# Sample attention of a hybrid decoder layer: the forget-bias round trip moved to the SyncE queue, the key, value and weight loads reordered behind it, and one key transpose moved ahead

## What was changed

The eight writes of the samples' tails and the nine reads of the samples' bias move from the GpSimd program to the SyncE program; the semaphores are split accordingly (`made_out` to `gain_out` and `bias_out`, `back_in` to `bias_in` and `x_back`). SyncE issues chunk 22 ahead of all keys. The keys and values of samples 0 and 1 come behind the prompt's last bias rows. The reads of the samples' bias come next, when all scores of the prompt are done, with a wait for the first of them to land; then chunks 23 and 25, keys 2 and 3, chunk 24, keys 4. Before, chunk 23 came ahead of keys 2 and 3, and chunks 25 and 24 behind keys 3 and 4. The x rows that the GpSimd program reloads no longer wait for the bias reads, and samples 0 and 1 wait for the bias separately. On VectorE, `keys_turned(2)` moves ahead of `sample_max(1)`.

```diff
@@ -266,7 +266,7 @@
             bias_out bias_in bias_made scores_ps scores_read negmax_made exp_done probs_made PT_ps PT_ev py_ps py_read
             qbd_zero qbd_made KT_made sscores_ps sscores_read snegmax_made sexp_done sprobs_made
             sPT_ps sPT_ev sy_ps sy_read merged tile_merged
-            gain_in brows_in adaF_made back_in made_out G1_in P34_in S_in G3_in op_ps op_sq mo_made x1_made x1_sq u_made h2tok_made h2T_ps h2T_made
+            gain_in brows_in adaF_made x_back gain_out G1_in P34_in S_in G3_in op_ps op_sq mo_made x1_made x1_sq u_made h2tok_made h2T_ps h2T_made
             ssf_ps
             late_in bgu_in slot_made router_ps topmax_made topexp_made chosen_made wtok_made rank_ps wt_ps wt_made
             last_ps moe_zeroed rounds_made 
@@ -429,6 +429,8 @@
             chunk(21)
             eng.wait_ge(s["F_made"], 2)
             eng.dma_start(sbias_d.rearrange("b r n -> (b r) n"), Fs[:, 0:PAST]).then_inc(s["bias_out"], 16)
+            for b in range(DB):
+                eng.dma_start(stail_d[:, b, :], Fs[H * b:H * b + H, PAST:PAST + DS]).then_inc(s["bias_out"], 16)
 
             def cached(b, g, c, in_):
                 for i in range(NPG):
@@ -450,22 +452,29 @@
                     eng.wait_ge(s["sy_ps"], b - 1)
                 cached(b, NPG, cache_v, v_in)
 
-            keys_in(0)
             chunk(22)
-            keys_in(1)
             eng.wait_ge(s["scores_read"], 4)
             bias_rows(8, 12)
-            values_in(0)
-            values_in(1)
             eng.wait_ge(s["scores_read"], 8)
             eng.wait_ge(s["bias_made"], 2)
             bias_rows(12, 16)
+            keys_in(0)
+            keys_in(1)
+            values_in(0)
+            values_in(1)
+            eng.wait_ge(s["bias_out"], 32 + 16 * DB)
+            eng.wait_ge(s["scores_ps"], H)
+            eng.dma_start(Ftail, stail_d.rearrange("r b q -> r (b q)").unsqueeze(1).to_broadcast([H, DS, NS])).then_inc(s["bias_in"], 16)
+            for b in range(DB):
+                eng.dma_start(qT[:, b, 0:PAST], sbias_d[b].unsqueeze(1).to_broadcast([H, DS, PAST])).then_inc(s["bias_in"], 16)
+                if b == 0:
+                    eng.wait_ge(s["bias_in"], 96 + 32)
             chunk(23)
+            chunk(25)
             keys_in(2)
             keys_in(3)
-            chunk(25)
+            chunk(24)
             keys_in(4)
-            chunk(24)
             for b in range(2, DB):
                 values_in(b)
                 if b + 3 < DB:
@@ -598,40 +607,30 @@
             eng.wait_ge(s["adaF_made"], 4)
             for g in range(4):
                 q = 32 * g
-                eng.dma_start(gain_p[:, g, :].unsqueeze(0), adaF[q:q + 1, :, :]).then_inc(s["made_out"], 16)
+                eng.dma_start(gain_p[:, g, :].unsqueeze(0), adaF[q:q + 1, :, :]).then_inc(s["gain_out"], 16)
                 for n in range(2):
                     eng.dma_start(gain_s[:, :, n, g, :], adaF[q + 1:q + NR, n, :].unsqueeze(1).to_broadcast([DB, DS, 512]))\
-                        .then_inc(s["made_out"], 16)
-            eng.wait_ge(s["F_made"], 2)
-            for b in range(DB):
-                eng.dma_start(stail_d[:, b, :], Fs[H * b:H * b + H, PAST:PAST + DS]).then_inc(s["made_out"], 16)
+                        .then_inc(s["gain_out"], 16)
             eng.wait_ge(s["rg_first"], 1)
             eng.memset(Qbd, 0.0).then_inc(s["qbd_zero"], 1)
             eng.wait_ge(s["scores_read"], H)
             eng.tensor_copy(KT[:, 0, :, PAST:PAST + NS], kT[:, :, SP_:T]).then_inc(s["tailk_made"], 1)
-            eng.wait_ge(s["bias_out"], 32)
-            eng.wait_ge(s["made_out"], 192 + 16 * DB)
-            eng.wait_ge(s["scores_ps"], H)
-            eng.dma_start(Ftail, stail_d.rearrange("r b q -> r (b q)").unsqueeze(1).to_broadcast([H, DS, NS])).then_inc(s["back_in"], 16)
-            for b in range(DB):
-                eng.dma_start(qT[:, b, 0:PAST], sbias_d[b].unsqueeze(1).to_broadcast([H, DS, PAST])).then_inc(s["back_in"], 16)
             eng.wait_ge(s["PT_ps"], H)
             eng.tensor_copy(KT[:, 1, :, PAST:PAST + NS], kT[:, :, SP_:T]).then_inc(s["tailk_made"], 1)
             eng.wait_ge(s["tailk_made"], 2)
             eng.wait_ge(s["scores_ps"], H)
-            eng.wait_ge(s["back_in"], 16 * (1 + DB))
             eng.dma_start(x1[:, 0:2 * D].rearrange("p (t n) -> p t n", t=2), x_prompt[0].rearrange("(t p) n -> p t n", p=128))\
-                .then_inc(s["back_in"], 16)
+                .then_inc(s["x_back"], 16)
             for h in range(2):
                 eng.dma_start(x1[64 * h:64 * h + 64, 2 * D:2 * D + 512], x_sample.rearrange("b q (h n) -> h (b q) n", h=2)[h])\
-                    .then_inc(s["back_in"], 16)
+                    .then_inc(s["x_back"], 16)
             def of_prompt(a, z):
                 return gain_p.rearrange("n g c -> (n g c)")[D * (a - 2):D * (z - 2)].unsqueeze(0).to_broadcast([128, D * (z - a)])
 
             def of_sample(c, h):
                 return gain_s.rearrange("b q n g c -> (b q) (n g c)")[:, D * (c - 2) + 512 * h:D * (c - 2) + 512 * h + 512]
 
-            eng.wait_ge(s["made_out"], 192 + 16 * DB)
+            eng.wait_ge(s["gain_out"], 192)
             eng.wait_ge(s["ada_mm"], 12)
             eng.wait_ge(s["out_states"], 96)
             link(eng.memset(tri, 1.0))
@@ -1178,8 +1177,8 @@
                 P, ps = Ss[:, b % 2, :], B[2]
                 if b >= 2:
                     eng.wait_ge(s["sPT_ps"], b - 1)
-                if b == 0:
-                    eng.wait_ge(s["back_in"], 16 * (1 + DB))
+                if b < 2:
+                    eng.wait_ge(s["bias_in"], 96 + 16 + 16 * (DB if b else 1))
                 TTo(P[:, 0:PAST], ps[:, 0:PAST], qT[:, b, 0:PAST], ALU.add).then_inc(s["sscores_read"], 1)
                 TTo(P[:, PAST:PAST + NS], ps[:, PAST:PAST + NS], smask[:, NS - DS - DS * b:2 * NS - DS - DS * b],
                     ALU.add).then_inc(s["sscores_read"], 1)
@@ -1250,8 +1249,8 @@
             sample_max(0)
             gate_tile(2)
             sample_norm(0)
+            keys_turned(2)
             sample_max(1)
-            keys_turned(2)
             eng.wait_ge(s["out_states"], 96)
             for o in range(2):
                 TTo(pair64[:, 64 * o:64 * o + 64], ident[:, 0:64], ident[:, 64:128], ALU.add).then_inc(s["wt_made"], 1)
@@ -1272,7 +1271,7 @@
 
             def residual(t):
                 eng.wait_ge(s["rs_made"], 2 + 2 * t)
-                eng.wait_ge(s["back_in"], 16 * (1 + DB) + 48)
+                eng.wait_ge(s["x_back"], 48)
                 eng.wait_ge(s["mo_made"], 2 * t + 2)
                 for i in (2 * t, 2 * t + 1):
                     STT(piece(x1, i), piece(mixed, i), r1[:, t:t + 1], piece(x1, i), ALU.mult, ALU.add).then_inc(s["x1_made"], 1)
```

## What the kernel has to compute

```python
def trunk_layer(x, c, lw, prev_conv, h0, reset_first, attn_fn):
    ada = jax.nn.silu(c) @ lw['w_ada'] + lw['b_ada']
    sh1, sc1, gt1, sh2, sc2, gt2 = [a[:, None, :] for a in jnp.split(ada, 6, axis=-1)]
    h = rms_norm(x, lw['g_mix_pre']) * (1.0 + sc1) + sh1
    out, st = mixer(h, prev_conv, h0, reset_first, attn_fn, lw)   # w_in, RG-LRU, attention, gates, w_out
    x = x + gt1 * rms_norm(out, lw['g_mix_post'])
    h = rms_norm(x, lw['g_ffn_pre']) * (1.0 + sc2) + sh2
    f = moe(h, lw['w_router'], lw['b_router'], lw['w_gate_up'], lw['b_gate_up'], lw['w_down'], lw['b_down'])
    return x + gt2 * rms_norm(f, lw['g_ffn_post']), st

def fox_sample(q, k, v, logf, cache_k, cache_v, cache_logf, page_table):
    db, ds = q.shape[:2]
    past = page_table.shape[1] * PAGE_SIZE
    k_all = jnp.concatenate([cache_k[page_table].reshape(db, past, N_HEADS, HEAD_DIM), k], axis=1)
    v_all = jnp.concatenate([cache_v[page_table].reshape(db, past, N_HEADS, HEAD_DIM), v], axis=1)
    lf_all = jnp.concatenate([cache_logf[page_table].reshape(db, past, N_HEADS), logf], axis=1)
    ft = jnp.swapaxes(jnp.cumsum(lf_all, axis=1), 1, 2)
    sc = jnp.einsum('bqhd,bkhd->bhqk', q, k_all) * HEAD_DIM ** -0.5
    bias = ft[:, :, past:, None] - ft[:, :, None, :]
    mask = jnp.arange(past + ds)[None, :] <= (past + jnp.arange(ds))[:, None]
    p = jax.nn.softmax(jnp.where(mask, sc + bias, -jnp.inf), axis=-1)
    return jnp.einsum('bhqk,bkhd->bqhd', p, v_all)
```

## Where the time went without the edit

| | |
|---|---|
| time, median of 3 runs | 1350.96 us (1350.82 to 1352.91) |
| profiled execution | 1350.96 us, span 1349.3 us |
| TensorE matmuls busy | 1280.7 us, 95% of the span |
| VectorE / ScalarE / GpSimd busy | 361.6 / 218.8 / 46.7 us |
| chain that ended last | TensorE 72%, DMA 24%, VectorE 2% |
| DMA rate over the span; in the stretch of the experts | 365 GB/s; 426 to 431 GB/s |
| TensorE busy from 280 to 300, 300 to 320, 320 to 340, 340 to 360 us | 20.00, 19.06, 19.67, 19.45 us of 20 |
| DMA rate in the same four stretches | 279, 303, 285, 245 GB/s |
| median time from issue to landing: a `w_out` half (2 MB), a page of values (512 KB), a quarter page of keys (128 KB) | 9.7, 8.7, 7.2 us |
| the 8 reads of the samples' bias (128 KB each), issue to landing | 2.3 to 2.6 us |

### One profiled run, no edit

How to read it: one execution, slowest core, us unless ns; L and a number is a source line. 1 busy time by engine, 2 the same in 40 slices (tenths; PEclk the granted TensorE clock), 3 DMA queues, 4 the chain that set the end, 5 groups by cost and what they waited for, 6 DMA issues and landing times.

```text
span 1349.3 us, 15432 instructions
## 1 busy us (share of the span) xinstructions
PE 1280.7 (95%) x6118; PEld 542.0 (40%) x6118; DVE 361.6 (27%) x757; ACT 218.8 (16%) x500; POOL 46.7 (3%) x95
## 2 busy tenths in 40 slices
PE   5999999999999999999999999999999999999996
PEld 2566466665453333333233233223423323342322
DVE  2541325776552121111212102121210212121122
ACT  2124424422220111011011011101101101110101
POOL 1100003010100000000000000000000000000000
PEclk9899999999999999999999999999999999999999
DMA  9847569589878999999999999999999999999992
GB/s 347 276 145 286 192 244 254 175 250 292 313 297 349 408 395 431 428 427 426 426 428 428 428 427 428 427 426 427 428 428 428 426 428 428 428 428 428 429 426 106
DMA packets 72718, 492.25 MB, mean 365 GB/s; under 512 B 12229, under 2 KB 25405, under 8 KB 44868
## 3 DMA queue, kind: packets, MB, share of 16 engines
q1 hardware_dynamic: 68708, 480.99, 88.0%
q0 software_dynamic: 3936, 10.21, 2.6%
HBM read 485.86 MB, written 5.32 MB: 364 GB/s over the span
## 4 chain that ended last, share of the span: by engine, by line
PE 72%; DMA 24%; DVE 2%; issue 1%; ACT 0%; SPq 0%; DVEq 0%; ACTq 0%
PE bank L1987 23%; DMA ring<-in_w_gate_up_dram 22%; PE bank L2014 10%; PE bank L1682 8%; PE bank L1709 5%; PE bank L1975 4%; PE bank L1945 4%; PE bank L1548 2%; PE bank L1670 2%; PE bank L1821 2%; PE bank L1622 2%; PE bank L1998 2%; DMA ring<-in_w_down_dram 2%; PE bank L1949 1%; PE bank L1796 1%; PE bank L1978 1%
## 5 line engine op out<-in xcount | busy, mean ns | idle before, releaser
L1987 PE MATMUL bank<-ring,hga 128*64 128x512 f32 x1024 | 236.7, 599 | 13.1 <-DMA ring<-in_w_gate_up_dram 13.1
L1987 PE MATMUL bank<-ring,work 128*64 128x512 f32 x992 | 229.5, 599 | 13.0 <-DMA ring<-in_w_gate_up_dram 9.3
L2014 PE MATMUL bank<-ring,work 128*64 128x512 f32 x1024 | 228.8, 597 | 8.6 <-DMA ring<-in_w_down_dram 8.5
L2014 PEld LDWEIGHTS bank<-ring,work 128*64 128x64 f32 x1024 | 73.1, 138 | 159.2 <-issue 140.6
L1987 PEld LDWEIGHTS bank<-ring,hga 128*64 128x64 f32 x1024 | 67.3, 136 | 158.4 <-issue 129.1
L1987 PEld LDWEIGHTS bank<-ring,work 128*64 128x64 f32 x992 | 65.1, 136 | 153.8 <-issue 127.9
L1459 DVE TENSOR_SCALAR work<-bank 128x512 f32<-128x512 f32 x32 | 22.1, 692 | 351.7 <-PE bank L1987 351.7
L1682 PE MATMUL bank<-hga,ring 128*128 128x320 f32 x384 | 108.1, 443 | 2.2 <-DVE hga L963 2.2
L877 ACT ACTIVATE work<-bank 64x512 f32<-64x512 f32 x60 | 35.5, 591 | 335.7 <-PE bank L2014 335.0
L1682 PEld LDWEIGHTS bank<-hga,ring 128*128 128x128 f32 x384 | 74.1, 194 | 36.8 <-issue 6.6
L1471 DVE TENSOR_TENSOR gbT<-gbT,bank 128x512 f32<-128x512 f32 x80 | 55.0, 687 | 115.4 <-PE bank L1975 80.0
(11 more groups left out here) (368 smaller groups left out, 872.1 us busy)
## 6 DMA issues: line engine op xcount, KB each, us to landing
ring<-in_w_gate_up_dram SPq DMA_DIRECT2D x126, 2048.0 KB, 22.3
ring<-in_w_down_dram SPq DMA_DIRECT2D x64, 2048.0 KB, 23.2
ring<-in_w_ada_dram SPq DMA_DIRECT2D x12, 2048.0 KB, 10.3
ring<-in_w_in_dram SPq DMA_DIRECT2D x12, 2048.0 KB, 11.2
ring<-in_cache_k_dram SPq DMA_DIRECT2D x64, 128.0 KB, 7.2
ring<-in_cache_v_dram SPq DMA_DIRECT2D x16, 512.0 KB, 8.7
ring<-in_w_out_dram SPq DMA_DIRECT2D x2, 2048.0 KB, 9.7
out_dram<-tok POOLq DMA_DIRECT2D x2, 1024.0 KB, 8.4
```

The costliest lines, as they stand in the source:

```text
L1987: last = mm(B[x + 2 * q][CAP * h:CAP * h + CAP, :], slots[:, k, CAP * x:CAP * x + CAP], units[k // 2][:, k % 2, 1024 * q + 512 * h:1024 * ...
L2014: last = mm(B[4 + y][CAP * j:CAP * j + CAP, :], actT[:, 4 * y + m, CAP * h:CAP * h + CAP], slot[:, m, 512 * j:512 * j + 512], start=(h == ...
```

## On the chip

Run time went up by 0.77%.

The changed kernel takes 1361.71 us (median of 4 runs, 1360.77 to 1362.64), the kernel before 1350.89 us on the same chip: a ratio of 1.0077, 95% interval 1.006 to 1.0093. It is slower by 10.8 us between the medians and 10.4 us by the ratio, outside the range of the prediction. The profiled execution took 1359.34 us, span 1357.6 us.

The account below looks back on a forecast made before the run. The prediction took TensorE as the bound between about 205 and 345 us. Removing waits of 0.94 + 0.33 = 1.3 us gave 1350.96 - 1.3 = 1349.7 us; it predicted 1349.5 us, between 1346.8 and 1352.0 us.

Parts of the forecast that it names:

- TensorE is the bound: Between about 205 and 345 us TensorE is the bound; the change is worth the TensorE idle time it removes there.
- The waits of 0.94 and 0.33 us: TensorE idle ahead of the values of samples 2 and 3; the first can be gained, the second perhaps, 1.3 us together.
- Most of what it moves has slack.: Most moved work delays nothing: bias reads land 2.3 to 2.6 us after issue, and their first sum waits for TensorE's scores.
- The keys of sample 2 were to land at 282 to 289 us: On the SyncE queue, behind chunk 23 and a half of w_out, with landings of about 10 us; 292 us thought less likely.
- The way to the other side: Keys of sample 2 at 292 us or later delay VectorE's maximum of sample 1; sample loops 2 to 3 us late, 1353.5 us.
- Turning the keys of sample 2 earlier: Uses 2.30 us of VectorE inside a stretch where it idled 3.14 us for TensorE; TensorE gains nothing directly.
- The values of sample 2 were to go out 2 us earlier: With the half of w_out some 10 us earlier, these loads leave about 2 us earlier and find an emptier queue.
- the forecast gain: 1.3 us less TensorE waiting ahead of the values of samples 2 and 3, moving the experts' weight stream up as much.

## Looking back

### Why the prediction was wrong

The cause of the outcome: the change puts 2 MB weight chunks onto the one load queue just where the DMA engines have no slack left, ahead of the small key loads, and at the same time makes VectorE wait for those keys before work that TensorE needs. One such chunk (chunk 23, weights of the gate projections) sent late in the kernel before makes that kernel slower by 0.43% (0.19% to 0.68%), where the whole change costs 0.77%. In the changed kernel the eight key loads of sample 2 landed 10.7 to 14.2 us after issue where they had landed in 2.4 to 2.9 us; VectorE stood 11.74 us, TensorE 8.67 us, and 1.99 us more went in matmuls at a lower clock. The stretch from the projection gb 2 to the first expert grew by 9.39 us, from 122.64 to 132.03 us, and all that follows it keeps its length (948.25 and 948.44 us).

Point by point:

1. TensorE is the bound, and the change is worth the idle time that it takes away there. The waits of 0.94 and 0.33 us ahead of the values of samples 2 and 3 are gone as forecast, but not by the way that was forecast (point 6). A bound that is busy almost throughout, however, says how little can be won and nothing of how much can be lost. The DMA engines were second, with a busy share of 0.98 from 276 to 290 us and 0.86 in the 14 us behind, and that reserve was what the change spent.

2. "Most of what it moves has slack." This step failed first. The forecast looked at when each load is needed, and chunk 23 did land in time. It did not look at which part of the DMA timeline the load leaves and which it enters: it left 25 us with a share of 0.36 and went in just ahead of and into a full stage. In the kernel before, with this load alone sent at 275 us and not at about 254 us on the same timeline, the stretch from gb 2 to the first expert grew by 5.39 us and the kernel took 1359.75 us against 1351.56 us in the median (ratio over all runs 1.0043, 1.0019 to 1.0068).

3. The keys of sample 2 were to land at 282 to 289 us, with landings of about 10 us. This is the term that was mis-sized, and it carried the judgement that the slow way was less likely. The last of them landed at 298.1 us. The landing itself was not far off, 10.7 to 14.2 us after issue, but the forecast took no time for the issue of the eight loads: SyncE sent the first at 277.8 us and the last at 286.7 us, 8.9 us apart, where the kernel before took 4.1 us. A forecast by the first load alone would have missed too, as that one landed at about 292 us. Chunk 23 (2 MB), the half of w_out (2 MB) and the reload of x (1 MB) were in flight with the keys, and from 290 to 304 us the engines moved only 262 GB/s at a share of 1.10. In these runs the time from issue to landing followed what was queued ahead: the same 128 KB loads took 2.4 to 2.9 us, 7.3 to 7.4 us behind one 2 MB load, and 10.7 to 14.2 us here.

4. The way to the other side that the forecast named, keys at 292 us or later and VectorE's maximum of sample 1 behind them, was the mechanism that came true. Its price was set at 2 to 3 us and 1353.5 us, and a slower kernel was given a chance of 0.10; it was 9.39 us of the stretch. The keys were 6 us later than its condition, and the lower clock after the wait was not in it.

5. Turning the keys of sample 2 earlier was to use idle time of VectorE. That is true only while the keys are there. Alone in the kernel before it costs 1.52 us of stretch and no measurable time (ratio 1.0003, 0.9978 to 1.0028). With the large loads in the old order and the rest as changed, putting the turn back too cut the stretch from 128.28 to 124.70 us, in one execution of each; their times do not differ clearly (ratios 1.0036 and 1.0033 to the kernel before). The early turn frees a key buffer sooner, so the keys of sample 4 went 15.3 us after gb 2 and not 16.6 us after it; how that would delay the values of sample 2, which come behind them in either kernel, is not shown. With the change as it was and the turn alone put back, VectorE still stood 6.68 us for the keys, TensorE 6.44 us, and the stretch was 130.49 us.

6. The values of sample 2 were to go out 2 us earlier and find an emptier queue. They went 9.4 us later, counted from gb 2, because the whole sample loop had been held up 8.67 us, and landed 5.0 to 8.8 us after issue where they had taken 8.9 to 10.6 us. That the forecast gain came is luck. With the keys put ahead of the half of w_out (chunk 25) alone, that first wait fell to 1.39 us and the values of sample 2 were late instead, by 6.51 us; the stretch stayed at 131.92 us. In this stage the order decided who waited, and moving one load passed the wait on.

The parts do not add up: chunk 23 alone accounts for 5.39 us, the three large loads put back win back only 3.75 us, and these with VectorE's order 7.33 us of the 9.39. The 2.06 us that are left lie with the bias traffic on SyncE, the late keys and values of samples 0 and 1, or the difference between one execution and another. Moving the bias reads back to GpSimd took idle time away (3.83 to 2.35 us over before) but the stretch did not shrink (129.37 against 128.28 us), since more matmuls fell into the low clock; as that run also sent the reload of x 4.1 us later, it does not clear the bias reads. That share stays open. So does part of the time outside the traces: the medians of the changed kernel and the kernel before differ by 10.8 us and their profiled spans by 8.3 us, and the kernel with loads and VectorE's order put back still has a ratio of 1.0033 (1.0007 to 1.0059), more than 2.06 us of stretch would give at the middle of that interval.

Two rules of the Trainium skill bear on this. "DMA: Bandwidth & Descriptors", section "Queues, rings and completion order", says that each DMA engine takes the descriptors of a queue in ring order. The trace agrees: the small keys behind two large chunks took over 10 us where they took 2.4 to 2.9 us with no chunk in flight. The same page, section "Issuing engines are not separate DMA queues", says that loads from different engines share the same 16 DMA engines. That fits the run with the bias reads moved to GpSimd, which freed SyncE but left the wait ahead of the values of sample 2 at 3.61 us.

### What to carry to other kernels

Before moving a load, write down the DMA share of the part of the timeline that it leaves and of the part that it enters; a 2 MB load that leaves a stretch at 0.36 and enters one at 0.98 is paid by whatever small load stands next in the queue. Take a landing time from a place with the same loads queued ahead, and add the time to issue all the parts of a load: here the eight parts took 8.9 us to send. When single executions of a kernel spread by 6 to 13 us, check a difference between two traces against the times before building on it. Keep work that waits for a DMA behind the work that the bounding engine needs next, and when a wait is cured look one or two steps further, since it may only have moved.

### What the runs showed of the hardware

- The lower clock after a wait costs a good part of the wait itself, and not in proportion. In the changed kernel TensorE's granted clock was 1.00 until TensorE stood idle from 294.2 us, and 0.50, its level of 1.2 GHz, from 298 to 306 us. Over the stretch busy time rose by 1.99 us after the wait of 8.67 us, by 1.48 us after one of 5.18 us, but by 4.38 us in the kernel with a wait of 3.61 us. With waits of 2.65 us and less it rose by 0.15 us at most. A long wait is not the only thing ahead of a low clock: in the kernel before it was 0.50 from 370 to 376 us too, where TensorE goes from the router's matmuls to the output projection of the samples and had stood for no more than 0.74 us at once. The part from those matmuls to the first expert is equally long in all kernels but one, the changed kernel with chunk 23 ahead of the bias reads, where 1.61 us of its 4.14 us of extra busy time lie. The Trainium skill, "TensorE: Matmul & The Clock Gate", section "HAM oscillation — how this bites in real kernels", says that waits for DMA between bursts of matmuls put the clock back to half; the rows agree, with 16 matmuls at 1.93 us behind the wait and 1.07 us a sample later.
- With large loads in flight SyncE can be slow to issue: one key load (128 KB) took it 0.32 us in most places and up to 1.90 us in the changed kernel, where the 16 key loads of samples 2 and 3 took 16.30 us. A full share alone does not do it: 8 such loads took 4.77 us from 301.14 us on, at a share of 1.04 to 1.10. Everything behind slow issues in the program of SyncE goes late as well.
- A full share does not mean one rate: from 276 to 290 us the changed kernel moved 362 GB/s at a share of 1.04, mostly the 2 MB chunks, and from 290 to 304 us 262 GB/s at 1.10, when the keys of samples 2 and 3, whose rows are 1 KB, and a half of w_out were in flight. That the short rows are the reason is not shown.
